# Decode step with prompt attention on one core: two softmax-denominator multiplications moved to earlier tiles, and the new key's product written to another buffer

**Profile.** The page is one execution under the profiler, slowest core; times in us unless marked ns, Lnnn a source line. Parts: engine busy times, 40 slices in busy tenths (PEclk is TensorE's granted clock), DMA queues, the critical chain, the costliest instruction groups (busy, mean ns, idle before and its releaser), DMA issues.

```text
span 3135.0 us, 44458 instructions
## 1 busy us (share of the span) xinstructions
PE 2950.3 (94%) x15701; PEld 2590.0 (83%) x15701; DVE 1378.8 (44%) x1896; ACT 757.0 (24%) x1525; POOL 1222.9 (39%) x589
## 2 busy tenths in 40 slices
PE   4999999877899999979999999999999999999998
PEld 4899999744455555559999999999999998999998
DVE  5312444476667776233165445444544552222221
ACT  7000333322233333341020000000000004443442
POOL 1111011167777777037662222222222214444443
PEclk9999999978899999989999999999999999999999
DMA  7222333347788888544441111111111115555553
GB/s 225 75 73 82 113 115 109 105 139 231 231 271 271 268 259 259 163 157 128 139 146 43 46 47 49 46 40 54 47 46 42 54 51 197 191 187 173 187 197 106
DMA packets 247894, 420.37 MB, mean 134 GB/s; under 512 B 44573, under 2 KB 152298, under 8 KB 243234
## 3 DMA queue, kind: packets, MB, share of 16 engines
q1 hardware_dynamic: 166850, 320.50, 32.3%
q10 hardware_dynamic: 80616, 97.07, 9.2%
q0 software_dynamic: 288, 1.05, 0.1%
HBM read 335.13 MB, written 83.46 MB: 134 GB/s over the span
## 4 chain that ended last, share of the span: by engine, by line
PE 76%; POOL 6%; DVE 6%; SPq 4%; issue 3%; DMA 3%; ACT 3%; ACTq 0%; POOLq 0%; DVEq 0%
PE PS L2565 35%; PE PS L2230 15%; PE PS L2653 5%; PE PS L2655 4%; PE PS L2654 4%; PE PS L2449 3%; POOL prod L943 3%; SPq L605 2%; DVE MP L1848 1%; PE PS L2556 1%; SPq L598 1%; DVE YT L2179 1%; DVE scw L1858 1%; PE PS L2433 1%; PE PS L2473 1%
## 5 line engine op out<-in xcount | busy, mean ns | idle before, releaser
L2565 PE MATMUL PS<-MH,VS 128*128 128x416 f32 (+1 forms) x4000 | 1080.4, 351 | 3.1 <-issue 3.1
L2565 PEld LDWEIGHTS PS<-MH,VS 128*128 128x128 f32 x4000 | 749.4, 188 | 13.3 <-issue 4.7
L2565 PE MATMUL PS<-ML,VS 128*128 128x416 f32 (+1 forms) x2000 | 699.6, 350 | 0.0
L2565 PEld LDWEIGHTS PS<-ML,VS 128*128 128x128 f32 x2000 | 376.0, 188 | 2.6 <-issue 0.8
L1096 POOL TENSOR_TENSOR DL<-DR,DH 128x1408 fp32r<-128x1408 f32 x80 | 258.6, 3233 | 287.4 <-ACT DH L1519 287.3
L943 POOL TENSOR_TENSOR prod<-Kpg,qb 128x1024 f32<-128x1024 f32 x128 | 303.2, 2369 | 84.2 <-DMA Kpg<-in_cache_k 31.8
L1025 POOL CAST VS<-VR 128x1024 fp32r<-128x1024 f32 x52 | 62.9, 1209 | 689.1 <-PE PS L2565 687.5
L2653 PE MATMUL PS<-GH,DH 128*128 128x416 f32 (+1 forms) x880 | 315.5, 358 | 15.0 <-DVE GL L2161 7.6
L2449 PE MATMUL PS<-PT,VA 128*65 128x416 f32 (+16 forms) x816 | 319.0, 474 | 4.0 <-ACT PT L1382 3.4
L2655 PE MATMUL PS<-GH,DL 128*128 128x416 f32 (+1 forms) x880 | 311.3, 354 | 0.0
L2654 PE MATMUL PS<-GL,DH 128*128 128x416 f32 (+1 forms) x880 | 309.8, 352 | 0.0
(11 more groups left out here) (286 smaller groups left out, 4288.2 us busy)
## 6 DMA issues: line engine op xcount, KB each, us to landing
Kpg<-in_cache_k SPq DMA_DIRECT2D x256, 256.0 KB, 4.4
Vpg<-in_cache_v SPq DMA_DIRECT2D x256, 256.0 KB, 4.8
DR<-in_w_down SPq DMA_DIRECT2D x80, 704.0 KB, 4.1
gT<-GO ACTq DMA_DIRECT2D x110, 208.0 KB, 2.0
VR<-in_w_up SPq DMA_DIRECT2D x44, 512.0 KB, 3.5
GRb<-gT SPq DMA_DIRECT2D x31, 416.0 KB, 5.1
WR<-in_w_stream SPq DMA_DIRECT2D x21, 512.0 KB, 3.5
GRa<-gT SPq DMA_DIRECT2D x24, 416.0 KB, 5.6
```

Of the source, the lines that this page charges most:

```text
L2565: mm = e.matmul(PS[:, j, 0:full(j)], w[:, u, k], x[:, k, j * BW:j * BW + full(j)], start=(k == 0 and q == 0), stop=(k == KC - 1 and q == 2))
```

**Timings so far.**

- time, median of 3 runs: 3132.49 us (3130.71 to 3136.74)
- profiled execution: 3136.74 us, span 3135.0 us
- PE busy: 2950.3 us (94%)
- DVE busy: 1378.8 us (44%)
- ACT busy: 757.0 us (24%)
- POOL busy: 1222.9 us (39%)
- PE / DVE / POOL busy, 1000 to 1100 us: 96.12 / 69.55 / 78.11 us
- DMA share and rate, 1000 to 1100 us: 0.86, 266 GB/s

**Computes.**

```python
def forget_attend(q, cq, qpos, k, v, ck, kpos):
    s = jnp.einsum('bqhd,bkhd->bhqk', q, k).astype(jnp.float32) * ATT_SCALE
    s = s + jnp.swapaxes(cq, 1, 2)[:, :, :, None] - jnp.swapaxes(ck, 1, 2)[:, :, None, :]
    s = jnp.where(kpos[None, :] <= qpos[:, None], s, -jnp.inf)
    p = jax.nn.softmax(s, axis=-1)
    return jnp.einsum('bhqk,bkhd->bqhd', p.astype(v.dtype), v)

def sample_attention(q, k, v, logf, k_past, v_past, logf_past):
    ...
    k_all = jnp.concatenate([k_past.astype(k.dtype), k], axis=1)
    v_all = jnp.concatenate([v_past.astype(v.dtype), v], axis=1)
    c = jnp.cumsum(jnp.concatenate([logf_past, logf], axis=1), axis=1)
    return forget_attend(q, c[:, p_len:], qpos, k_all, v_all, c, kpos)
```

**Change tried.** In heads 1 to 6 the two halves of `times` go from tiles 42 and 44 to tiles 16 and 18, and the store from tile 45 to 19; the last head had these places already. In `scores_end` the product of the new key with the query is no longer written over the key in `knb` but into the first slot of `prod` (one partition, 512 elements), and summed from there. Since GpSimd writes that slot with the next sample's first product, that product now waits until `scores_end` of the sample before has summed.

```diff
     if not first:
-        for t, step in ((1, "evict last"), (2, "row out"), (6, "invert"), (8, "turned"), (12, "spread"), (42, "times"),
-                        (44, "times"), (45, "store")) if not last else \
-                ((1, "evict last"), (2, "row out"), (6, "invert"), (8, "turned"), (12, "spread"), (16, "times"),
-                 (18, "times"), (19, "store")):
+        for t, step in ((1, "evict last"), (2, "row out"), (6, "invert"), (8, "turned"), (12, "spread"), (16, "times"),
+                        (18, "times"), (19, "store")):
             plan[t].append((step, 0))
@@ pool_products
                     if done > 3:
                         e.wait_ge(kd, done - 3)
+                    if g == 0 and s:
+                        e.wait_ge(kf, 4 * s - 2)
                     if done:
                         e.wait_ge(kpp, done)
@@ scores_end
-                e.tensor_tensor(knb[:, v], knb[:, v], qb[0:1, v], ALU.mult).then_inc(kp, 1)
+                p = prod[0:1, 0, 0]
+                e.tensor_tensor(p, knb[:, v], qb[0:1, v], ALU.mult).then_inc(kp, 1)
                 e.wait_ge(kp, s + 1)
-                e.tensor_reduce(scw[0:1, v, 0, :], knb[:, v].rearrange("p (h d) -> p h d", d=HD), AX.X, ALU.add).then_inc(kf, 1)
+                e.tensor_reduce(scw[0:1, v, 0, :], p.rearrange("p (h d) -> p h d", d=HD), AX.X, ALU.add).then_inc(kf, 1)
```

**Predicted.** TensorE was taken to set the pace, 95 to 97% busy in the heads between 900 and 1300 us. Six heads at +0.5 and -1 us gave -3 to +3 us, so 3131 us was expected, range 3119 to 3143.

**Effect.** The kernel now needs 0.61% more time.

The changed kernel takes 3152.72 us (median of 4 runs, 3152.13 to 3153.83) against 3131.6 us before, 21.1 us more. The ratio is 1.0061, with a 95% interval from 1.0049 to 1.0074: slower, by less than 1% and clear of the interval. (The quotient of the two medians is 1.0067.) All 29 timed runs of the changed kernel lie between 3145.83 and 3159.69 us, with a median of 3152.13.

What follows compares the result with a forecast made beforehand.

Steps and rivals of the forecast that it cites:

- The price of the moved work: Tiles 16 and 18 of heads 1 to 6: two multiplications of 1.22 us each, 2.44 us per head, mostly absorbed.
- What is left after absorption: Heads 1 to 6, from tile 16: vector engine's waits for TensorE absorb most of 2.44 us, leaving 0 to 0.5 us a head.
- The sum: Six heads times +0.5 and -1 us, given as -3 to +3 us, within what the runs differ by.
- a product shortened by about 1 us while GpSimd stands: New key's multiplication: GpSimd idle meanwhile, which may shorten that step by up to about 1 us a head.
- The factors' arrival in time: Before tile 16: the copy goes out at 1142.96, lands at 1150.5, and tile 16 is reached near 1152.
- GpSimd's room for the later first product: Start of a head: first product starts 6.3 us later; GpSimd has more room, standing up to 14.2 us there.
- The strongest way to be slower, 3144 us: Middle of six heads: earlier store and multiplications delay key pages, products and maxima by 2 us each; slower overall given 0.23.

**Why the prediction was wrong.**

The prediction said no change, 3131 us within 3119 to 3143. The kernel became 21.1 us slower (3131.6 to 3152.72 us).

The main cause: the two multiplications, each with two operands in SBUF, were moved from a place where GpSimd stands idle to one where it works without a break on the coming head's queries and keys, and there they wait for its instructions. The twelve moved multiplications take 43.8 us instead of 14.6. The score maxima queue behind them, TensorE waits for the maxima, and its granted clock falls. With the same places and a one-operand reduction over as many elements in their stead the kernel took 3133.49 us beside 3130.32 us for the kernel before; with the multiplications and the store moved, but the new key's product left in `knb` and no wait added to GpSimd, it took 3153.09 us.

- *The price of the moved work: this step failed.* The prediction took 1.22 us per multiplication from the old place and set 2.44 us for the pair against the vector engine's idle time behind tile 16, 1.31 us before one maximum alone. At the new place the pair takes 7.5 to 7.7 us in five of the six heads and 6.1 us in the other. At the old place, in the head from 1126 us, GpSimd's last product ended at 1191.14 us, the first multiplication started at 1192.34 us, and GpSimd stood until 1206.47. At the new place lie two casts and two subtractions of GpSimd, 13 us in one piece. The price of an instruction was carried over to other neighbours.
- *What is left after absorption: this step failed with it.* Priced at 0 to 0.5 us a head, it was 2.75 us on the mean of six heads (16.5 us in all). By about half, 8.7 us, TensorE stood longer; by the other half, 7.8 us, it was busy longer on the same work, as its granted clock touched the 1.2 GHz level (0.50) in each of the six heads behind its stands for the maxima.
- *The sum.* Six heads at 0 to +0.5 us and at -1 to 0 us make -6 to +3 us, and not -3 to +3; the miss does not hang on it.
- *The trace before held a warning.* The new key's product, 512 elements on one partition, took between 669 and 2459 ns there: 0.67 us in the last of its eight places, where GpSimd stood, and 2.17 to 2.46 us in five others, beside GpSimd's products. The prediction used just this (a product shortened by about 1 us while GpSimd stands) for the new key's product and not for the moved multiplications.
- *What was missed is also written down.* The Trainium skill, page SBUF — State Buffer, section "Who interferes with whom", says that a vector instruction with two SBUF inputs contends with a GpSimd instruction that reads SBUF, under an exclusive lock, and that a reduction never does so on trn2. The traces agree on both: 1.22 became up to 4.83 us for the multiplication, the GpSimd subtractions went from 4.62 to 5.36 us, and 128 reductions of 128x1024 elements in SBUF took 1.195 to 1.221 us each in the same kernel.
- *The factors' arrival in time: right.* The prediction had the copy of the inverted denominators land before tile 16. No multiplication in the six heads waits for it; the waits for it, 21.0 us in two, lie in the last head, as they did before.
- *GpSimd's room for the later first product: right.* The prediction had GpSimd start the next sample's first product 6.3 us later and absorb that in its idle time at the start of a head. With the product's new buffer and GpSimd's wait alone GpSimd stood 5.7 us on the mean of five waits, and the kernel took 3129.47 us, a ratio of 0.9998 (0.9988 to 1.0007). The new key's product did become shorter, by 1.5 us at the median, more than the 1 us forecast, and that gave nothing measurable.
- *The strongest way to be slower, 3144 us, named the right place and the wrong size.* It had the multiplications and the store delay the middle of the head by 2 us in each of six heads, gave no reason for so much, and got too little.
- *A second way by which the wait spreads.* The store sits in ScalarE's stream and waits for the second multiplication, so the exponentials behind it stood up to 4.9 us. With the store back at tile 45 the kernel took 3147.88 us, ratio 1.0050 (1.0033 to 1.0067), which lies inside the reach of the full change, 1.0061 (1.0049 to 1.0074). It is the smaller part if it is one.

**What to carry to other kernels.**

Before a vector instruction with two SBUF operands is moved, look at what GpSimd does at the new place: its price there is its own time plus what is left of GpSimd's instruction, here 1.2 against up to 4.8 us. Idle time of the vector engine at the target says little if that idle time lies beside long GpSimd instructions. Where TensorE is close to full, a short stand can cost about twice its length, as the clock falls behind it: here 8.7 us more of standing came with 7.8 us more of busy time on the same matmuls.

**What the runs showed of the hardware that was not expected.**

The standing shows as busy time: the twelve moved multiplications are recorded with 29 us more, and no wait row names GpSimd. Only the spread of one line's durations tells of it: over its 16 multiplications the minimum, median and maximum are 1009, 1216 and 1224 ns before and 1009, 2708 and 4826 ns after. The standing works both ways, about 0.74 us on each of the two subtractions of a head. A reduction with its operand in SBUF was free of it: 1.21 us at each of the twelve places. TensorE's granted clock fell to 0.50 behind stands shorter than 3 us: 1.66 us in the head at 920 us, 2.84 us in the one at 1079 us.
